# Low parts of the weights written into the slots of their chunks, with eight chunk slots, six high slots and splits five chunks ahead

**Trace summary.** How to read it: one execution, slowest core, us unless ns; L and a number is a source line. 1 busy time by engine, 2 the same in 40 slices (tenths; PEclk the granted TensorE clock), 3 DMA queues, 4 the chain that set the end, 5 groups by cost and what they waited for, 6 DMA issues and landing times.

```text
span 793.3 us, 11264 instructions; the slowest of 8 cores (787.3 to 793.3 us)
## 1 busy us (share of the span) xinstructions
PE 712.0 (90%) x4369; PEld 505.8 (64%) x4369; DVE 537.2 (68%) x839; ACT 395.6 (50%) x569; POOL 68.8 (9%) x72
## 2 busy tenths in 40 slices
PE   5789999999989969899889888999999997978994
PEld 4247777897767854466455455569999744545662
DVE  0576766782111125899668999988999827888875
ACT  4432222412112135557556767667777625765772
POOL 0530000000000040110401000001212002000000
PEclk9999999999999979899999999999999998999998
DMA  8999999946658277578998899987777945999992
GB/s 261 338 331 312 309 315 330 317 128 226 218 191 255 86 247 226 196 245 272 311 295 279 276 279 292 310 272 220 217 231 232 267 164 173 291 329 303 289 324 98
DMA packets 56838, 203.39 MB, mean 256 GB/s; under 512 B 6824, under 2 KB 7080, under 8 KB 56072
## 3 DMA queue, kind: packets, MB, share of 16 engines
q1 hardware_dynamic: 55056, 195.92, 77.6%
q0 software_dynamic: 1728, 6.75, 2.7%
HBM read 200.86 MB, written 1.77 MB: 255 GB/s over the span
## 4 chain that ended last, share of the span: by engine, by line
PE 63%; DVE 16%; DMA 11%; ACT 5%; issue 3%; POOL 0%; SPq 0%; POOLq 0%; ACTq 0%
PE bank L536 60%; DVE w_lo L1284 9%; DMA raw<-w_own 5%; ACT w_hi L1039 3%; DMA raw<-w_kv 2%; DMA wide_slots<-w_ada 1%; DMA raw<-w_ada 1%; DMA x_n<-x_t 1%; DVE e_att L1646 1%; PE bank L560 1%; DMA wide_slots<-w_kv 1%; PE bank L930 1%; DVE mxs L1641 1%; DVE e_att L1638 1%; ACT junk L1039 0%
## 5 line engine op out<-in xcount | busy, mean ns | idle before, releaser
L1284 DVE TENSOR_TENSOR w_lo<-raw,w_hi 128x1024 fp32r<-128x1024 f32 (+1 forms) x269 | 318.1, 1203 | 116.8 <-ACT w_hi L1039 115.9
L1039 ACT ACTIVATE w_hi<-raw 128x1024 fp32r<-128x1024 f32 (+1 forms) x269 | 275.6, 1031 | 231.2 <-PE bank L536 123.4
L536 PE MATMUL bank<-w_hi,own_hi 128*72 128x512 f32 x272 | 117.9, 434 | 8.3 <-DVE w_lo L1284 7.5
L536 PE MATMUL bank<-w_hi,own_lo 128*72 128x512 f32 x272 | 111.1, 408 | 0.0
L536 PE MATMUL bank<-w_lo,own_hi 128*72 128x512 f32 x272 | 110.9, 408 | 0.0
L536 PE MATMUL bank<-h_hi,w_hi 128*128 128x256 f32 x448 | 94.6, 292 | 0.2 <-DVE h_lo L1330 0.2
L536 PE MATMUL bank<-h_lo,w_hi 128*128 128x256 f32 x448 | 90.2, 283 | 0.0
L536 PE MATMUL bank<-h_hi,w_lo 128*128 128x256 f32 x448 | 90.0, 282 | 0.0
L536 PEld LDWEIGHTS bank<-h_hi,w_hi 128*128 128x128 f32 x448 | 68.9, 188 | 31.1 <-DVE ka_t L1352 15.9
L536 PEld LDWEIGHTS bank<-h_hi,w_lo 128*128 128x128 f32 x448 | 69.4, 188 | 0.0
L536 PEld LDWEIGHTS bank<-h_lo,w_hi 128*128 128x128 f32 x448 | 69.4, 188 | 0.0
(11 more groups left out here) (309 smaller groups left out, 986.6 us busy)
## 6 DMA issues: line engine op xcount, KB each, us to landing
raw<-w_own SPq DMA_DIRECT2D x232, 512.0 KB, 5.7
raw<-w_ada SPq DMA_DIRECT2D x55, 512.0 KB, 7.7
wide_slots<-w_ada SPq DMA_DIRECT2D x41, 512.0 KB, 11.8
raw<-w_kv SPq DMA_DIRECT2D x21, 512.0 KB, 5.8
x_n<-x_t SPq DMA_DIRECT2D x4, 1040.0 KB, 11.0
raw<-x_tok SPq DMA_DIRECT2D x16, 256.0 KB, 5.2
wide_slots<-w_kv SPq DMA_DIRECT2D x7, 512.0 KB, 5.6
mask<-mask POOLq DMA_DIRECT2D x1, 1480.0 KB, 9.0
```

The source lines that it names most:

```text
L536: return nc.tensor.matmul(out, lhsT, rhs, start=start, stop=stop, skip_group_check=True)
L1039: return nc.scalar.activation(out, in_, func, **kw)
L1284: V.tensor_tensor(w_lo[:, m % SPLIT, 0:n], raw_of("w", m)[0][:, 0:n], w_hi[:, m % SPLIT, 0:n], ALU.subtract).then_inc(lo_dve, 1)
```

**Timings so far.**

- median time of 3 runs: 798.76 us (798.48 to 802.17)
- profiled execution, its own time: 795.07 us
- its span (slowest core): 793.3 us, cores 787.3 to 793.3
- TensorE busy: 712.0 us (90%)
- VectorE busy: 537.2 us (68%)
- ScalarE busy: 395.6 us (50%)
- weight-load queue's share of the 16 DMA engines: 77.6%
- chain that ended last: PE 63%, DVE 16%, DMA 11%, ACT 5%

**Task.**

```python
mod = silu(c) @ w_ada + b_ada                    # 2048 x 6144: the "ada" weights
shift, scale, gate = split(mod, 3)
h = rmsnorm(x, norm_pre) * (1 + scale) + shift   # 520 rows on a core
u = h @ w_in
q_a, k_a, v_a, z_a, q_m, k_m, v_m, o_m, z_m, i_m, f_m, g_a, g_m = split_in(u)
att = rmsnorm(diff_attention(q_a, k_a, v_a)) * (1 - lam_init)
y_a = (att * silu(z_a)) @ w_br_a
y_m = (sigmoid(o_m) * rmsnorm(mlstm(q_m, k_m, v_m, i_m, f_m)) * silu(z_m)) @ w_br_m
y = (sigmoid(g_a) * y_a + sigmoid(g_m) * y_m) @ w_out
out = x + gate * rmsnorm(y, norm_post)           # also out: keys, values, mLSTM states
```

**Patch.** The region of the low parts is gone. The ring has eight slots in `raw` (twelve up to the end of the k/v stage) and six for high parts; VectorE writes a low part over the chunk it came from. A weight chunk's slot is therefore given back when TensorE has used it. Splits run five steps ahead. Only ada block 0 stands ahead of the keys; blocks 1 and 2 are used within group 0, two chunks after each of its tiles. The key chunks come after the fourth and eighth ada chunk of a group, and the gate's ada chunks are dealt out 4, 4, 0 to the k/v chunks.

```diff
--- before.py
+++ after.py
@@ -59,10 +59,10 @@
 
 
 CHUNK = 1024
-RAW = 6
-SPLIT = 4
+RAW = 8
+SPLIT = 6
 XN_DVE = 4
-AHEAD = 3
+AHEAD = 5
 JB = 8
 NH = 12
 HQ = OWN // 2
@@ -70,7 +70,7 @@
 ADA_BLOCKS = 12
 ADA_SS = 8
 ADA_CH = 8
-GATE_CH = (3, 3, 2)
+GATE_CH = (4, 4, 0)
 KV_TILES = 14
 T_KM, T_VM, T_VA = 8, 12, 13
 KV_CH = 2 * KV_TILES
@@ -127,13 +127,17 @@
 KA_CH = 2 * GROUPS
 KA_T = HA
 FIRST_GATE = ADA_SS * ADA_CH
-STREAM = [("ada", n) for n in range(4)] + [("w", 0)] + [("ada", n) for n in range(4, 2 * ADA_CH)] + [("w", 1)]
+STREAM = [("ada", n) for n in range(ADA_CH)] + [("w", 0)]
 for _g in range(GROUPS):
     for _t in range(ADA_CH):
-        if _g + 2 < ADA_SS:
+        if _g == 0:
+            STREAM += [("ada", ADA_CH + 2 * _t), ("ada", ADA_CH + 2 * _t + 1)]
+            if _t == 1:
+                STREAM.append(("w", 1))
+        elif _g + 2 < ADA_SS:
             STREAM.append(("ada", (_g + 2) * ADA_CH + _t))
-        if _g + 1 < GROUPS and _t % 4 == 1:
-            STREAM.append(("w", 2 * _g + 2 + _t // 4))
+        if _g + 1 < GROUPS and _t in ((3, 7) if _g else (5, 7)):
+            STREAM.append(("w", 2 * _g + 2 + (_t == 7)))
 GATE_AT = {}
 for _m in range(KA_CH, KV_CH):
     STREAM.append(("w", _m))
@@ -219,7 +223,7 @@
     ctx = ExitStack()
     with ctx:
 
-        regions = (("H", 2 * KT * T), ("KV", 16624), ("RAW", RAW * CHUNK), ("HI", SPLIT * CHUNK), ("LO", SPLIT * CHUNK),
+        regions = (("H", 2 * KT * T), ("KV", 16624), ("RAW", RAW * CHUNK), ("HI", SPLIT * CHUNK), 
                    ("A", 2 * KT * NQ), ("STAGE", 2 * T), ("SMALL", 2240))
         origin = (nc.sbuf_base + 63) // 64 * 64
         start, size, at, top = {}, {}, {}, 0
@@ -247,7 +251,7 @@
 
         raw = sb("raw", "RAW", [P, RAW, CHUNK])
         w_hi = sb("w_hi", "HI", [P, SPLIT, CHUNK], F32R)
-        w_lo = sb("w_lo", "LO", [P, SPLIT, CHUNK], F32R)
+        raw_lo = sb("raw_lo", "RAW", [P, RAW, CHUNK], F32R, off=0)
 
 
         h_hi = sb("h_hi", "H", [P, KT, T], F32R, off=0)
@@ -262,6 +266,7 @@
 
         ka_t = sb("ka_t", "KV", [P, HA, T], off=0)
         wide_slots = sb("wide_slots", "KV", [P, NT, CHUNK])
+        wide_lo = sb("wide_lo", "KV", [P, NT, CHUNK], F32R, off=at["KV"] - NT * CHUNK)
         at_m = at["KV"]
         x_n = sb("x_n", "KV", [P, KT, T], off=at_m)
 
@@ -476,6 +481,11 @@
         def pair(hd):
             return (B2, B3) if hd % 2 == 0 else (B6, B7)
 
+        def lo_of(m):
+
+            slot = SLOT[AT_STREAM[("w", m)]]
+            return raw_lo[:, slot] if slot < RAW else wide_lo[:, slot - RAW, :]
+
         def raw_of(kind, i):
 
             n = AT_STREAM[(kind, i)]
@@ -510,7 +520,7 @@
                 if last is not None:
 
                     was, j = STREAM[last]
-                    sp.wait_ge(ada_used if was == "ada" else lo_dve, j + 1)
+                    sp.wait_ge(*((ada_used, j + 1) if was == "ada" else used(j)))
                 slot, (ready, _) = raw_of(kind, i)
                 if kind == "ada":
                     sp.dma_start(slot, w_ada[i]).then_inc(ready, 16)
@@ -564,9 +574,9 @@
 
                 c = slice(col, col + P)
                 a, b = (x[:, 0:n] for x, n in zip(banks, (HA_, HB_)))
-                for n, (w, h) in enumerate(((w_hi, h_hi), (w_hi, h_lo), (w_lo, h_hi))):
-                    mm(a, w[:, m % SPLIT, c], h[:, kt, 0:HA_], start and n == 0, stop and n == 2)
-                    done = mm(b, w[:, m % SPLIT, c], h[:, kt, HA_:T], start and n == 0, stop and n == 2)
+                for n, (w, h) in enumerate(((w_hi[:, m % SPLIT], h_hi), (w_hi[:, m % SPLIT], h_lo), (lo_of(m), h_hi))):
+                    mm(a, w[:, c], h[:, kt, 0:HA_], start and n == 0, stop and n == 2)
+                    done = mm(b, w[:, c], h[:, kt, HA_:T], start and n == 0, stop and n == 2)
                 return done
 
             def own_keys(j):
@@ -604,16 +614,17 @@
             for r in range(ADA_CH):
                 ada_chunk(r)
             mod_columns(0)
-            for r in range(ADA_CH, 2 * ADA_CH):
-                ada_chunk(r)
             for g in range(GROUPS):
 
                 for t in range(KA_T):
                     key_product(g, t)
-                    if g + 2 < ADA_SS and t % 2 == 0:
+                    if g == 0:
+                        ada_chunk(ADA_CH + 2 * t)
+                        ada_chunk(ADA_CH + 2 * t + 1)
+                    elif g + 2 < ADA_SS and t % 2 == 0:
                         ada_chunk((g + 2) * ADA_CH + t)
                         ada_chunk((g + 2) * ADA_CH + t + 1)
-                    if t == 1 and g + 1 < GROUPS:
+                    if t == (1 if g else 4) and g + 1 < GROUPS:
                         mod_columns(g + 1)
 
             for m in range(KA_CH, KV_CH):
@@ -682,7 +693,7 @@
                     c = slice(j * BW, (j + 1) * BW)
                     mm(out, hi[:, kt, :], w_hi[:, m % SPLIT, c], f, False)
                     mm(out, lo[:, kt, :], w_hi[:, m % SPLIT, c], False, False)
-                    done = mm(out, hi[:, kt, :], w_lo[:, m % SPLIT, c], False, l)
+                    done = mm(out, hi[:, kt, :], lo_of(m)[:, c], False, l)
                 done.then_inc(gemm_used, 1)
 
             def mixed_rows(f):
@@ -701,11 +712,11 @@
                 out = ax_banks(f)
                 for i in range(NT):
                     c = slice(i * P, (i + 1) * P)
-                    for n, (w, a) in enumerate(((w_hi, am_hi), (w_hi, am_lo), (w_lo, am_hi))):
+                    for n, (w, a) in enumerate(((w_hi[:, m % SPLIT], am_hi), (w_hi[:, m % SPLIT], am_lo), (lo_of(m), am_hi))):
                         for x in range(2):
                             q0 = max(2 * i - 4 * x, 0) * JB
                             if q0 < HQ:
-                                done = mm(out[x][:, 0:NH * HQ].rearrange("p (h q) -> p h q", h=NH)[:, :, q0:HQ], w[:, m % SPLIT, c],
+                                done = mm(out[x][:, 0:NH * HQ].rearrange("p (h q) -> p h q", h=NH)[:, :, q0:HQ], w[:, c],
                                           a[:, i, x, :, q0:HQ], i == 0 and n == 0, i == 2 * x + 1 and n == 2)
                 done.then_inc(gemm_used, 1)
 
@@ -725,7 +736,7 @@
                     at_h = h if kind == "a" else HA + h
                     c = slice(h * width, (h + 1) * width)
                     mm(out, ax_hi[:, f % 2, at_h, :], w_hi[:, m % SPLIT, c], f == 0 and h % per == 0, False)
-                    mm(out, ax_hi[:, f % 2, at_h, :], w_lo[:, m % SPLIT, c], False, False)
+                    mm(out, ax_hi[:, f % 2, at_h, :], lo_of(m)[:, c], False, False)
                     done = mm(out, ax_lo[:, f % 2, at_h, :], w_hi[:, m % SPLIT, c], False, f == KT - 1)
                 done.then_inc(gemm_used, 1)
 
@@ -1113,9 +1124,8 @@
                     for kt in range(KT):
                         go(own_hi[:, kt, 0:OWN].rearrange("p (j r) -> p j r", j=JB), own_cols(h_hi[:, kt, 0:TP]).bitcast(F32))
                     go(own_hi[:, :, OWN:NQ], h_hi[:, :, TP:T].bitcast(F32)).then_inc(own_a, 1)
-                if (m - KA_CH - 5) % 3 == 0 and m >= KA_CH + 5:
-                    ada_rows(ADA_SS + (m - KA_CH - 5) // 3)
-            tile_out(KV_TILES - 1)
+                if (m - KA_CH - 4) % 3 == 0 and KA_CH + 4 <= m < KA_CH + 14:
+                    ada_rows(ADA_SS + (m - KA_CH - 4) // 3)
             act.wait_ge(if_ps, 1)
             act.wait_ge(kv_tr, 3)
             go(gfi[:, 0:HA_], B0[0:16, 0:HA_])
@@ -1281,7 +1291,7 @@
             def split_lo(m):
                 dve.wait_ge(hi_ready, m + 1)
                 n = wide(m)
-                V.tensor_tensor(w_lo[:, m % SPLIT, 0:n], raw_of("w", m)[0][:, 0:n], w_hi[:, m % SPLIT, 0:n], ALU.subtract).then_inc(lo_dve, 1)
+                V.tensor_tensor(lo_of(m)[:, 0:n], raw_of("w", m)[0][:, 0:n], w_hi[:, m % SPLIT, 0:n], ALU.subtract).then_inc(lo_dve, 1)
 
             V.memset(eps[:], EPS)
             V.memset(ones[:], 1.0)
@@ -1351,16 +1361,16 @@
                         else:
                             done = V.tensor_tensor(ka_t[:, t, cols], ka_t[:, t, cols], part, ALU.add)
                     done.then_inc(ka_sum, 1)
-                    if g + 1 < GROUPS and t == 1:
+                    if g + 1 < GROUPS and t == (1 if g else 4):
                         mod_out(g + 1)
                         group_scale(g + 1)
-                    if g + 1 < GROUPS and t == 2:
+                    if g + 1 < GROUPS and t == (2 if g else 5):
                         tile_input(2 * g + 2)
-                    if g + 1 < GROUPS and t == 4:
+                    if g + 1 < GROUPS and t == (4 if g else 6):
                         tile_input(2 * g + 3)
-                    if t == 4:
+                    if t == (4 if g else 6):
                         split_lo(2 * g + 2)
-                    if g + 1 < GROUPS and t == 6:
+                    if g + 1 < GROUPS and t == (6 if g else 7):
                         split_lo(2 * g + 3)
 
             dve.wait_ge(ka_sum, KA_T * GROUPS)
@@ -1379,12 +1389,12 @@
```

(8 more changed lines are left out.)

**Predicted.** It took TensorE as gap-free in the key stage, and VectorE (88.15 of 100 us) and TensorE (87.77) as busy through the attention heads. 799 + 20 (keys) - 4 (k/v) - 7 (own-column) = 808 us, range 788 to 826.

**After the run.** New time over old: 1.0966, so slower.

The changed kernel took 875.35 us (873.68 to 878.57), against 798.62 before (four runs of each): 1.0966 times, 95% interval 1.0907 to 1.1026. The profiled execution's span went from 793.3 to 873.5 us, with the same 203.39 MB moved and the same work on VectorE (538.0 us busy against 537.2).

A forecast was written before the change was run, and what follows sets the result against it.

The forecast's parts named there:

- The direction: Whole kernel: slower, chance 0.70; within 0.5%, 0.09; faster by over 0.5%, 0.21.
- the reason that it gave: Key stage: loads standing for key chunks' slots, with other key terms, make the keys end about 20 us later.
- its three stages: Key stage about 20 us longer, k/v stage perhaps 4 us shorter, own-column stage 7 us shorter.
- an earlier start of the keys: Key stage: with only ada block zero ahead, keys start near 45 us instead of 54.35, 9 us gained.
- the step with the wrong sign: Own-column stage: eight slots and a lead of five let loads run further ahead, offset by later side work: 7 us gained.
- this mechanism: Key stage: twice a group the load queue stands until TensorE has used a key chunk; 14 to 32 us lost, groups 1 to 5.
- the 19 that went into the sum: Key stage, groups 1 to 5: loss taken from queue stands over ten halves, 19 us out of 14 to 32.
- The term that was too small: Key stage: half a group takes its load's landing (3.6 to 5.4 us) plus 6.2 us, against 8.4 before.
- 0.55 for any ada chunk: Key stage: TensorE's time for one ada chunk, about 0.55 us.
- a piece of 25.85 us for the last two groups: Key stage: two last groups without ada take 25.85 us together, so one key tile is about 1.5 us.
- 6 + 4.5 us longer: Key stage, group 0: some 6 us lost to queue stands, 4.5 us for holding sixteen ada chunks.
- forecast 4 us shorter: k/v stage: with twelve slots, perhaps 4 us given back.

**Why the prediction was wrong.**

It forecast 808 us, slower by some 9; the kernel took 875.35, slower by 77. The direction was right, and for the reason that it gave: with the own-column stage mended by a lead of three, the key stage's loss alone still made the kernel slower (819.27 us). But none of its three stages had the right size, and one had the wrong sign. On the traces the slowest core lost 80.2 us: 51.2 in the key stage, minus 11.9 in the k/v stage, 43.2 in the own-column stage, minus 2.3 for an earlier start of the keys.

**The main cause has two parts, each a load that waits for a slot which only TensorE's use gives back.** With both undone and all else of the change kept, the kernel took 778.05 us, 0.9756 of before.

1. *The own-column stage: a lead of five in eight slots.* The prediction expected eight slots and the longer lead to let loads run further ahead and to win 7 us here; the stage became 43.2 us longer. This is the step with the wrong sign. It took a longer lead for freedom and set the lateness of the side work against it without following the round. VectorE works in program order: the softmax step of step s + 3 stands behind the split of chunk s + 8. With eight slots that chunk's load waits until TensorE has used chunk s. And TensorE needs the softmax step's result before chunk s + 5. So from the use of chunk s to chunk s + 5 there is a load (4.92 us), the high copy (1.07), the low part (1.23), the softmax step (0.25 + 0.76) and the transposes, whatever the engines have free; then come the remaining chunks of the head. A head took 15.64 us against 12.67, while VectorE, TensorE and DMA all stood below their shares of before. Of the 20.8 us that seven heads lost, TensorE stood 9.4; the other 11.5 are the same 336 matmuls at a granted clock of 0.88 instead of 1.00. The other 22 us of the 43.2 lie ahead of and behind the heads, where no round was followed; 8.8 of them are one stretch behind the values in which the granted clock was 0.73 against 0.89. With the lead put back to three and nothing else changed, a head took 12.53 us and the stage 491.5 instead of 553.1. With a lead of four, nine slots gave 12.66 us a head and eight slots 13.26: the slots less the lead decide, not the lead alone. A lead of five with ten slots was not run.

2. *The key stage: an ada load behind a key chunk's slot.* The prediction named this mechanism: twice a group the queue stands until TensorE has used a key chunk. It priced groups 1 to 5 at 14 to 32 us, say 19. They took 83.65 us before and 114.41 after, 30.8 longer: at the top of that range and well over the 19 that went into the sum. The term that was too small is the rest of the round. Half a group was put at the landing of its first load plus 6.2 us; in the seven halves with such a wait and a full clock it took the landing plus 6.8 to 7.3 (4.30 of 11.59 us from 108.41 to 120.00, 3.64 of 10.85 from there to 130.85). Two ada chunks side by side took TensorE 1.00 us, and one behind a wait took 0.98 by itself, where the prediction had 0.55 for any ada chunk. In two of the ten halves the granted clock fell as well, to 0.86 and 0.87, and they took 12.6 and 13.2 us. With a ring of their own for the key chunks the key stage took 39.8 us less, 138.6 instead of 178.4.

**The other terms.** The prediction gained 9 us by an earlier start of the keys, from 54.35 us to 45. The 45 was right; the 54.35 was misread, as that piece of the chain of waits begins behind tile 1. The keys began at 46.96 before and at 44.62 after, 2.3 us earlier, and TensorE then stood from 46.3 to 48.89 for the second half of `h`. The prediction also took a piece of 25.85 us for the last two groups: its 216 matmuls are fourteen key tiles and the first chunk of the k/v stage, so a tile is 25.85 x 12 / 216 = 1.44 us and not 1.5. Group 0 was put at 6 + 4.5 us longer; from its first product to that of group 1 it took 40.3 us against 19.9, so 20.4 longer. Of what the key stage lost, 11.4 us stayed with the key chunks in their own ring. That is not waiting for loads, for which TensorE stood less than 1 us there: it stood 2.63 us for the second half of `h`, its granted clock was 0.50 up to 55 us, and eight more ada chunks stood in group 0. So the move of blocks 1 and 2 into group 0 cost about 9 us net (11.4 less the earlier start). The k/v stage was forecast 4 us shorter and was 11.9 shorter on the profiled core, about 6 to 7 on the others: TensorE, busy 103.4 of 109 us there before, became busy 96.3 of 97, at a clock of 1.00 throughout.

The Trainium skill says of this kind of gap, in "Perfetto Trace Analysis", section Identifying Performance Opportunities, that the same bubble coming again and again on the engine that should be full can mean that the buffers are too few. By that rule the trace agrees: one bubble per head before the same transposes, 2.3 to 3.9 us after against 1.0 to 2.3 before, and at most 1.9 with a lead of three. Here the count alone was not the fault, though: with the same eight slots and a lead of three the own-column stage was shorter than before the change, 491.5 us against 509.9.

Left open is what makes the own-column stage 18.4 us shorter than in the kernel before with eight slots and a lead of three. ScalarE's waits for TensorE fell from 128.0 to 11.3 us. That points to the high slots less the lead, three there and one in the kernel before; no run varied these alone. Left open is also why the granted clock falls behind some waits and not behind others.

**What to carry to other kernels.**

When a buffer is given back by its last reader instead of an earlier one, follow the whole round: which slot does the load behind each piece of in-order work wait for, how many steps back was it used, and do those steps last longer than a load and its preparation? A longer lead in a ring of fixed size shortens that distance. In one issue queue a long-held buffer also holds up everything behind it, so give buffers of different lifetimes rings of their own; here that and a lead of three turned a loss of 9.7% into a gain of 2.4%.

**What the runs showed of the hardware.**

- Of loads that are issued together the later ones take longer from issue to landing. Of those issued from 120.00 us on, the first was there after 3.64 us. Of the five issued from 59.94 us on in group 0, with the DMA engines idle just before (share 0.00 from 55 to 60 us), the fifth was there at 73.21, 10.88 us after its own issue.
- TensorE's granted clock was 0.72 in the stretch from 30 to 60 us after (1.00 before), in which it stood idle for 6.86 us ahead of the first key product; a pair of key matmuls then took 0.64 us, at a granted clock of 0.50 from 45 to 50 us, where it takes 0.40 at the full 2.4 GHz. The Trainium skill says in "TensorE: Matmul & The Clock Gate", Part 1, that the half rate is the idle state and that activity lifts it; the trace agrees, with 0.40 us from 53.79 on.
- In seven heads in which TensorE stood 2.3 to 3.9 us each before the transposes, its granted clock was 0.88 and its 336 matmuls kept it busy 90.26 us; where it stood 1.0 to 2.3 us, before the change, it was 1.00 and they took 78.81.
- Two ada chunks side by side took TensorE 1.00 us, one alone behind a wait 0.98.
- Writing the low part over its own chunk costs VectorE nothing: 1195 ns on average against 1203 into a tile of its own.
